# Turning the down product's output with VectorE and on-chip transfers instead of TensorE

## The chip, the cores and the metric

One core of a Trainium2 chip runs the whole program in one launch. The metric is the device time in microseconds (us), the median of several runs. PE is TensorE (PEld its weight loads), DVE is VectorE, ACT is ScalarE, POOL is GpSimd, and SP is SyncE, which computes nothing and issues most DMAs; SPq, ACTq and POOLq in the rows are an engine's instruction queue. Lines (L1348) are those of the kernel before.

## What is computed

One layer of a hybrid decoder on 544 token rows (512 prompt rows and 32 sample rows), float32. Attention and a recurrent branch are merged into x; this change concerns the end of the layer:

```
f = rmsnorm(x, g_ffn_pre)
g_, u_ = jnp.split(f @ w_gate_up, 2, axis=-1)
x = x + rmsnorm((jax.nn.silu(g_) * u_) @ w_down, g_ffn_post)
```

w_down is 2816 x 1024, and the output rows y_prompt (512 x 1024) and y_sample (32 x 1024) are token-major: one row per token, 4 KB long.

## The kernel before, in words

**The work is channel-major.** A product's output has 128 channels on the partitions and the 544 tokens along the free dimension, in two halves of 272 (256 prompt tokens and 16 sample tokens each). Every weight tile is split into a rounded part and a remainder (`w_hi` by ACT, `w_lo` by DVE), and every product is three matmuls for each k tile and half: hi by hi, lo by hi, hi by lo.

**The down stage** makes eight output tiles of 128 channels (m = 0 to 7). Each takes 22 k tiles, so 132 matmuls of 272 columns, in three chunks c of 8, 8 and 6 k tiles. The weights come through a ring of two slots. For chunk i, SP waits until the remainder of chunk i-2 is made and issues two DMAs into `w_raw` (`load`, L563); ACT waits for PE's end of chunk i-2 and copies to `w_hi` (`hi`, L1398); DVE subtracts into `w_lo` (`lo`, L1870); PE waits for that at the chunk's start (`split_ready`). When tile m is done, ACT copies it from PSUM to `yg` with the channel's norm weight (`y_evacuate`, L1792) and squares it into `ysq`; DVE adds the squares into `yacc` (`y_square`, L2354).

**The turn to token rows** is then TensorE's: `y_T` (L1343) stands in PE's instruction order behind chunk 0 of the next tile, four 128x128 transposes and one of the 32 sample columns into PSUM. It is called seven times, for tiles 0 to 6. ACT copies the result to `ytok` (`y_copy`, L1828). The last tile goes in halves: its squares and the two half tiles close the norm sums (`norm_part`, matmuls with a column of ones, L1357) and are turned by `half_T` (L1366); ACT takes the root, DVE multiplies and adds x (`ytok` L2391), and SP stores five groups of rows. `y_cols` (L537) picks a group's columns out of a channel-major buffer; before, they are 128 neighbouring columns.

**Each engine runs its own instruction list in order**, and semaphores tie the lists together. Nothing else orders the work. Two other places matter here. At the start ACT issues three DMAs (`g_row`, `bktab`, `rel33`, L1405 to L1408), and DVE's first norm waits for `g_row` alone. In the output-projection stage POOL issues `g_post`, a row of x, `g_ffn` and then twelve small DMAs (`xs`, `gs_post`, `gs_ffn`, L882 to L889), and `x1_rows` (L2131) of the first prompt group waits only for `g_post` and `g_ffn`.

Of the kernel before, what the change touches and what calls it, by code (L numbers as in the profile page):

```python
# [28 lines left out]
AP = bass.AP  # L29

P = 128
# [86 lines left out]
def program(nc, x_prompt, x_sample, cache_k, cache_v, page_table, state_conv, state_h,  # L118
# [186 lines left out]
    ytok = put("ytok", [P, TT + 1, D], where=w)  # L305
    assert w[0] <= x1_at
# [21 lines left out]
    with ExitStack() as ctx:  # L328
# [15 lines left out]
        g_in = sem("g_in")  # L344
# [57 lines left out]
        xs_in = sem("xs_in")  # L402
# [53 lines left out]
        y_free = sem("y_free")  # L456
        y_sq_last = sem("y_sq_last")
# [97 lines left out]
        def _(sp_):  # L555
# [217 lines left out]
        def _(e):  # L773
# [111 lines left out]
            for g in range(NG):  # L885
                rows = slice(TS * g, TS * g + TS)
                e.dma_start(xs[rows, :], xst[:, g * QW:(g + 1) * QW]).then_inc(xs_in, 16)
                e.dma_start(gs_post[rows, :], AP(norm_mix_post.tensor, g * QW, [[0, TS], [1, QW]])).then_inc(xs_in, 16)
                e.dma_start(gs_ffn[rows, :], AP(norm_ffn_pre.tensor, g * QW, [[0, TS], [1, QW]])).then_inc(xs_in, 16)  # L889
# [11 lines left out]
            for tt in range(TT):  # L901
                e.dma_start(x1tok[:, tt, :], x1_dram[tt * P:tt * P + P, :]).then_inc(x1_back, 16)
# [4 lines left out]
        def _(e):  # L907
# [44 lines left out]
            e.wait_ge(rel_in, 32)  # L952
# [377 lines left out]
            def down(m, odd, between=None, tail=False):  # L1330
                for c in range(3):
# [9 lines left out]
                    if c == 0 and between is not None:  # L1341
                        y_T(between, 1 - odd)

            def y_T(m, s):
                e.wait_ge(y_free, m + 3)
                e.wait_ge(yt_free, m + 1)
                for tt in range(TT):
                    e.transpose(ps[:, YT_BANK, tt * P:tt * P + P], y_cols(yg[s][:, :], tt), ident[:, :])  # L1348
                e.transpose(ps[0:TS, YT_BANK + 1, 0:P], y_cols(yg[s][:, :], TT), ident[:, :]).then_inc(yt_ready, 1)
# [4 lines left out]
            with e.Fori(0, (KD - 2) // 2) as n:  # L1354
                down(n * 2 + 1, 1, n * 2)
                down(n * 2 + 2, 0, n * 2 + 1)
# [9 lines left out]
            def half_T(h):  # L1366

                e.wait_ge(y_free, KD + 2 + h)
                e.wait_ge(yt_free, KD + h)
# [10 lines left out]
            y_T(KD - 2, 0)  # L1380
# [16 lines left out]
        def _(e):  # L1397
# [7 lines left out]
            e.dma_start(g_row[:, :], AP(norm_mix_pre.tensor, 0, [[0, P], [1, D]])).then_inc(g_in, 16)  # L1405
# [412 lines left out]
            def half_copy(h):  # L1818

                m, tts = KD - 1, slice(2 * h, 2 * h + 2)  # L1820
                e.wait_ge(yt_ready, KD + h)
# [6 lines left out]
            def y_copy(m):  # L1828
                e.wait_ge(yt_ready, m + 1)
                e.activation(ytok[:, 0:TT, bass.ds(m * P, P)], ps[:, 4, :].rearrange("p (tt c) -> p tt c", c=P), ACT.Copy)  # L1830
                e.activation(ytok[0:TS, TT, bass.ds(m * P, P)], ps[0:TS, 5, 0:P], ACT.Copy).then_inc(yt_free, 1)
# [21 lines left out]
            y_copy(KD - 2)  # L1853
# [567 lines left out]
```

## Time and profile before

| what | value |
|---|---|
| time, median of 3 runs | 792.16 us (791.99 to 793.08) |
| the profiled execution: its own time | 786.45 us |
| its span, first to last instruction | 784.7 us |
| mean granted TensorE clock | 0.996 |
| PE busy | 769.8 us (98%), 6053 matmuls |
| DVE, ACT, POOL busy | 476.7, 356.7 and 67.4 us |
| chain that ended last | PE 85%, SPq 5%, the rest 10% |

The profiled execution is one run taken by the hardware profiler; its time is not one of the three. A chain is read backwards: from the last instruction to what released it, and so on; a piece named PE is a stretch in which the chain runs through PE's instructions. In the rows, "out<-in" names the tile written and the tiles read, and a duration of an engine's instruction in ns stands as min/median/max.

### The profile page before, as it was taken

The page shows a single profiled execution, that of the slowest core. Times are in us where ns is not written, and L with a number is a line of the kernel's source. Part 1 is how long each engine was busy: PE and PEld are TensorE (multiplying, and loading weights), DVE is VectorE, ACT ScalarE, POOL GpSimd, SP SyncE. Part 2 cuts the span into 40 slices and gives each one's busy share as a digit, 9 for nine tenths or more (in the row PEclk, how much of TensorE's full clock was granted, in tenths as well). Part 3 has the DMA queues.
Part 4 walks back from the last instruction along what each step waited for, and adds up shares of the span by engine and source line. Part 5 has one row for each costly group of instructions (what it writes and reads, how often), then busy time and mean ns, then how long its engine had stood idle before and what let it go on. Part 6 is the DMA issues. An engine that isn't in the chain of part 4 may idle for free.

```text
span 784.7 us, 16426 instructions
## 1 busy us (share of the span) xinstructions
PE 769.8 (98%) x6053; PEld 729.9 (93%) x6053; DVE 476.7 (61%) x747; ACT 356.7 (45%) x618; POOL 67.4 (9%) x152
## 2 busy tenths in 40 slices
PE   9999999999999999999999999999999999999996
PEld 8888978998899899987799999999999999999995
DVE  5565746747747634784468887777877784222223
ACT  6435435525534622343456555554555563223232
POOL 4511202102102010012000000000000010000000
PEclk9999999999999999999999999999999999999998
DMA  7655556545454125525460333332233143222312
GB/s 209 183 131 116 146 117 138 148 111 137 121 134 97 54 85 162 161 76 182 167 183 12 109 108 107 107 101 83 86 104 107 53 158 105 75 89 78 98 49 114
DMA packets 180737, 90.26 MB, mean 115 GB/s; under 512 B 48773, under 2 KB 174169, under 8 KB 180698
## 3 DMA queue, kind: packets, MB, share of 16 engines
q1 hardware_dynamic: 177886, 82.67, 37.7%
q0 software_dynamic: 2576, 6.45, 2.5%
q10 hardware_dynamic: 236, 0.61, 0.3%
q8 instruction: 25, 0.41, 0.2%
q14 instruction: 14, 0.11, 0.0%
HBM read 82.89 MB, written 6.81 MB: 114 GB/s over the span
## 4 chain that ended last, share of the span: by engine, by line
PE 85%; SPq 5%; DMA 2%; ACT 2%; POOL 2%; issue 2%; DVE 1%; DVEq 0%; POOLq 0%; ACTq 0%
PE ps L1260 27%; PE ps L917 26%; PE ps L1325 17%; PE ps L1159 6%; PE ps L1229 3%; SPq L587 2%; SPq L598 1%; PE ps L1018 1%; PE ps L1032 1%; PE ps L1050 1%; DMA x_tok<-in_x_prompt_dram 1%; SPq L568 1%; SPq L605 1%; ACT x_sq L1416 1%; DMA bias_rev<-dist_shift 1%
## 5 line engine op out<-in xcount | busy, mean ns | idle before, releaser
L1873 DVE TENSOR_TENSOR w_lo<-w_raw,w_hi 128x1024 fp32r<-128x1024 f32 (+1 forms) x68 | 80.9, 1191 | 143.1 <-ACT w_hi L1402 142.8
L1402 ACT ACTIVATE w_hi<-w_raw 128x1024 fp32r<-128x1024 f32 (+1 forms) x68 | 70.0, 1031 | 131.7 <-PE ps L1325 82.6
L917 PE MATMUL ps<-xin_hi,w_hi 128*128 128x272 f32 x576 | 125.2, 296 | 1.6 <-DVE xin_lo L1896 0.9
L917 PE MATMUL ps<-xin_hi,w_lo 128*128 128x272 f32 x576 | 120.4, 288 | 0.0
L917 PE MATMUL ps<-xin_lo,w_hi 128*128 128x272 f32 x576 | 120.2, 288 | 0.0
L917 PEld LDWEIGHTS ps<-xin_hi,w_hi 128*128 128x128 f32 x576 | 90.3, 188 | 10.1 <-issue 7.6
L917 PEld LDWEIGHTS ps<-xin_lo,w_hi 128*128 128x128 f32 x576 | 90.9, 188 | 0.0
L917 PEld LDWEIGHTS ps<-xin_hi,w_lo 128*128 128x128 f32 x576 | 90.6, 189 | 0.0
L1325 PE MATMUL ps<-hid_hi,w_hi 128*128 128x272 f32 x352 | 76.0, 291 | 0.4 <-DVE hid_lo L2275 0.4
L1325 PE MATMUL ps<-hid_lo,w_hi 128*128 128x272 f32 x352 | 74.9, 287 | 0.0
L1325 PE MATMUL ps<-hid_hi,w_lo 128*128 128x272 f32 x352 | 74.9, 288 | 0.0
L1325 PEld LDWEIGHTS ps<-hid_hi,w_hi 128*128 128x128 f32 x352 | 55.9, 188 | 0.7 <-issue 0.6
L1325 PEld LDWEIGHTS ps<-hid_lo,w_hi 128*128 128x128 f32 x352 | 56.3, 188 | 0.0
L1325 PEld LDWEIGHTS ps<-hid_hi,w_lo 128*128 128x128 f32 x352 | 55.9, 188 | 0.0
L1260 PE MATMUL ps<-xq_lo,b_hi 128*128 128x272 f32 x160 | 46.6, 292 | 0.0
L1260 PE MATMUL ps<-xq_hi,a_hi 128*128 128x272 f32 x160 | 46.3, 289 | 0.3 <-DVE xq_lo L2206 0.3
L1260 PE MATMUL ps<-xq_hi,a_lo 128*128 128x272 f32 x160 | 46.4, 290 | 0.0
L1260 PE MATMUL ps<-xq_hi,c_hi 128*128 128x272 f32 x160 | 46.1, 288 | 0.1
L1260 PE MATMUL ps<-xq_lo,a_hi 128*128 128x272 f32 x160 | 46.2, 289 | 0.0
L1260 PE MATMUL ps<-xq_hi,b_hi 128*128 128x272 f32 x160 | 46.2, 288 | 0.0
L1260 PE MATMUL ps<-xq_hi,b_lo 128*128 128x272 f32 x160 | 46.1, 288 | 0.0
L1260 PE MATMUL ps<-xq_hi,c_lo 128*128 128x272 f32 x160 | 45.9, 287 | 0.0
(337 smaller groups left out, 1746.6 us busy)
## 6 DMA issues: line engine op xcount, KB each, us to landing
w_raw<-in_w_in_dram SPq DMA_DIRECT2D x72, 256.0 KB, 3.4
g_raw<-in_w_gate_up_dram SPq DMA_DIRECT2D x40, 256.0 KB, 3.7
w_raw<-in_w_down_dram SPq DMA_DIRECT2D x40, 256.0 KB, 2.8
u_raw<-in_w_gate_up_dram SPq DMA_DIRECT2D x20, 256.0 KB, 3.1
e_raw<-in_w_gate_up_dram SPq DMA_DIRECT2D x20, 256.0 KB, 4.2
kc<-in_cache_k_dram SPq DMA_DIRECT2D x64, 64.0 KB
vc<-in_cache_v_dram SPq DMA_DIRECT2D x64, 64.0 KB
wo_raw<-in_w_out_dram SPq DMA_DIRECT2D x12, 256.0 KB, 4.1
```

The source lines that it names most:

```text
L568: e.dma_start(w_raw[s][:, k0:k1, :], src[:, k0:k1, :]).then_inc(w_in_slot[s], 16)
L587: e.dma_start(kc[:, j, :], page_of(cache_k, it, j).rearrange("o t (b c) -> b (o t) c", c=BLK)).then_inc(kc_in, 16)
L598: e.dma_start(vc[:, j, :], page_of(cache_v, it, j).rearrange("o (i a) c -> a (o i) c", i=BLK)).then_inc(vc_in, 16)
L605: e.dma_start(dst, buf[BLK * a:BLK * a + BLK, :].rearrange("p (b j) -> p b j", j=BLK)).then_inc(kv_out, 16)
L917: mm = e.matmul(ps[:, bank + h, 0:HT], wt[:, kw, :], xt[:, kx, h * HT:h * HT + HT], start=first and wt is wh and xt is xh, stop=last and ( ...
L1018: mm = e.matmul(ps[:, SCORE_BANK[h], score_cols(qt)], qT[rows, qt * P:(qt + 1) * P], kT[rows, 0:(qt + 1) * P], start=True, stop=True)
L1159: mm = e.matmul(ps[:, o_bank(tt) + c, :], xt[:, k, tt * P:tt * P + P], wt[:, c * NHALF:(c + 1) * NHALF], start=k == K_ORDER[0] and xt is x ...
L1229: mm = e.matmul(ps[:, 4 * m + 2 * c + h, 0:HT], wt[:, k, :], xt[:, x, k % KQ, :], start=k == 0 and wt is wh and xt is xq_hi, stop=k == KD ...
L1260: mm = e.matmul(ps[:, bank, 0:HT], wt[:, k0 + k, :], xt[:, x, k, :], start=first and k == 0 and wt is wh and xt is xq_hi, stop=last and k ...
L1325: mm = e.matmul(ps[:, D_BANK[odd] + h, 0:HT], wt[:, k, :], x, start=first and k == ks[0] and wt is wh and not lo_x, stop=last and k == ks[ ...
L1402: e.activation((to or w_hi[s])[:, 0:k, :], w_raw[s][:, 0:k, :], ACT.Copy).then_inc(hi_done, count)
L1873: e.tensor_tensor(wl[:, 0:k, :], w_raw[s][:, 0:k, :], wh[:, 0:k, :].bitcast(F32), ALU.subtract).then_inc(lo_done, count)
```

## The change

PE no longer turns tiles 0 to 6 (`y_T`) and ACT no longer copies them (`y_copy`). ACT's evacuation writes the prompt columns of a half in another order, four instructions in place of one. DVE transposes the 32x32 blocks of `yg` into a new buffer `yz`, and twelve DMAs per tile, issued by SP behind the weight loads of the tile after next (four behind each chunk's load), carry the blocks from `yz` to `ytok`. The token a partition of `ytok` holds changes with it: groups 0 and 1 take the even and the odd tokens of the first 256, groups 2 and 3 those of the second, in the last tile's columns (`y_cols`), in the loads of x and in the stores (`token_rows`). The semaphores `g_in` and `xs_in` are merged into `rel_in` and `row_in`, and the waits are raised to the merged counts.

```diff
+    yz = [put(f"yz{i}", [P, T], where=w) for i in range(2)]
         def y_cols(buf, tt):
-            c0 = 2 * P if tt == TT else tt * P + (tt // 2) * TS
-            return buf[:, c0:c0 + (TS if tt == TT else P)]
+            if tt == TT:
+                return buf[:, 2 * P:2 * P + TS]
+            c0 = tt // 2 * (2 * P + TS)
+            return buf[:, c0:c0 + 2 * P].rearrange("p (n s) -> p s n", s=2)[:, tt % 2]
+        def token_rows(rows, tt):
+            first = tt // 2 * (2 * P) + tt % 2
+            return AP(rows.tensor, first * D, [[2 * D, P], [1, D]])
             load_down(0, 2, 0)
+            def move_y(m, s, part):
+                tile = bass.ds(m * P, P)
+                prompt = ytok[:, 0:TT, tile].rearrange("p t (d c) -> p t d c", c=BLK)
+                sample = ytok[0:TS, TT, tile].rearrange("p (d c) -> p d c", c=BLK)
+                if part == 0:
+                    count = e.to_reg(m + 1)
+                    e.wait_ge(consts, C_ZERO)
+                    e.wait_ge(y_turned, count)
+                for d in range(P // BLK):
+                    rows = slice(BLK * d, BLK * d + BLK)
+                    if part < 2:
+                        c0 = part * (2 * P + TS)
+                        e.dma_start(prompt[:, 2 * part:2 * part + 2, d, :], yz[s][rows, c0:c0 + 2 * P]).then_inc(y_moved, 16)
+                    else:
+                        e.dma_start(sample[:, d, :], yz[s][rows, 2 * P:2 * P + TS]).then_inc(y_moved, 16)
...
                     for c in range(3):
                         load_down(n * 2 + m2, c, (m2 * 3 + c) % 2)
+                        move_y(n * 2 + (m2 - 2), m2, c)
+            for c in range(3):
+                move_y(KD - 2, 0, c)
...
-                    e.dma_start(y_prompt[0, tt * P:(tt + 1) * P, :], ytok[:, tt, :]).then_inc(y_out, 16)
+                    e.dma_start(token_rows(y_prompt, tt), ytok[:, tt, :]).then_inc(y_out, 16)
...
-                e.dma_start(xs[rows, :], xst[:, g * QW:(g + 1) * QW]).then_inc(xs_in, 16)
+                e.dma_start(xs[rows, :], xst[:, g * QW:(g + 1) * QW]).then_inc(row_in, 16)
...
-                e.dma_start(x1tok[:, tt, :], x1_dram[tt * P:tt * P + P, :]).then_inc(x1_back, 16)
+                e.dma_start(x1tok[:, tt, :], token_rows(x1_dram, tt)).then_inc(x1_back, 16)
...
-                    if c == 0 and between is not None:
-                        y_T(between, 1 - odd)
...
-            y_T(KD - 2, 0)
...
-            e.dma_start(g_row[:, :], AP(norm_mix_pre.tensor, 0, [[0, P], [1, D]])).then_inc(g_in, 16)
+            e.dma_start(g_row[:, :], AP(norm_mix_pre.tensor, 0, [[0, P], [1, D]])).then_inc(rel_in, 16)
...
             def y_evacuate(m, s):
                 e.wait_ge(tile_done, m * 3 + (C_DOWN + 5))
-                e.activation(halves(yg[s][:, :]), two(D_PAIR[s]), ACT.Identity, scale=prm[:, bass.ds(m + 48, 1)])
                 e.wait_ge(ysq_used, m + 1)
+                for h in range(2):
+                    bank, c0, t0 = 2 * D_PAIR[s] + h, h * (2 * P + TS), h * HS
+                    e.activation(yg[s][:, c0:c0 + 2 * P].rearrange("p (b i) -> p i b", i=BLK),
+                                 ps[:, bank, t0:t0 + 2 * P].rearrange("p (i b) -> p i b", i=BLK),
+                                 ACT.Identity, scale=prm[:, bass.ds(m + 48, 1)])
+                    e.activation(yg[s][:, 2 * P + t0:2 * P + t0 + HS], ps[:, bank, (1 - h) * 2 * P:(1 - h) * 2 * P + HS],
+                                 ACT.Identity, scale=prm[:, bass.ds(m + 48, 1)])
                 e.activation(halves(ysq[:, :]), two(D_PAIR[s]), ACT.Square).then_inc(y_free, 1)
...
-                y_copy(m - 1)
...
-            e.wait_ge(g_in, 16)
+            e.wait_ge(rel_in, 48)
...
-                e.wait_ge(row_in, 32)
+                e.wait_ge(row_in, 224)
...
-            def y_square(m):
+            def y_square(m, s):
                 e.wait_ge(y_free, m + 3)
+                if not isinstance(m, int):
+                    e.wait_ge(y_moved, m * 192 - 176)
+                e.transpose(yz[s][:, :], yg[s][:, :]).then_inc(y_turned, 1)
                 e.wait_ge(ysq_used, m + 1)
                 e.tensor_tensor(yacc[:, :], yacc[:, :], ysq[:, :], ALU.add).then_inc(ysq_used, 1)
...
+                e.wait_ge(y_moved, 192 * (KD - 1) + 16)
                 for tt in (0, 1) if h == 0 else (2, 3, TT):
```

## Rows read from the trace of the kernel before

**Rows 1.** Busy time by engine, one down tile: engine (instructions), clock, DMA share.
```profile
657.00:674.00 17.00, 17.00 (x138) 16.99 (x138) 3.96 (x5) 4.71 (x7) 0.00 (x0) 1.00 0.29 86
```

**Rows 2.** The chain that ended last, down stage: start us, us, what.
```profile
660.51 0.44 PE ps L1348 x4
660.95 0.11 PE ps L1349
661.05 16.60 PE ps L1325 x132
...
772.18 0.79 PE ps L1362 x8
772.97 0.28 PE ps L1371 x2
...
776.00 1.27 PE ps L1362 x12
777.26 0.37 PE ps L1371 x2
```

**Rows 3.** Timeline of ACT and DVE across the end of tile 0.
```profile
655.54 0.70 ACT L1794 ACTIVATE yg<-ps,prm 128x544 f32<-128x544 f32 x1
656.14 0.61 ACT L1796 ACTIVATE ysq<-ps 128x544 f32<-128x544 f32 x1
656.81 0.72 DVE L2357 TENSOR_TENSOR yacc<-yacc,ysq 128x544 f32<-128x544 f32 x1
660.55 0.85 ACT L1402 ACTIVATE w_hi<-w_raw 128x768 fp32r<-128x768 f32 x1 [3.79 <-PE ps L1325]
661.42 0.96 DVE L1873 TENSOR_TENSOR w_lo<-w_raw,w_hi 128x768 fp32r<-128x768 f32 x1 [3.90 <-ACT w_hi L1402]
```

**Rows 4.** ACT groups by shape: count, busy us, mean ns, idle before.
```profile
L1454 ACT ACTIVATE kcT<-ps 128x512 f32<-128x512 f32 x2 | 2.3, 1130 | 7.8 <-PE ps L991 7.8
...
L1822 ACT ACTIVATE ytok<-ps 128x256 f32<-128x256 f32 x2 | 0.8, 384 | 0.1
```

**Rows 5.** Instructions on the tile kc: durations, first and last start.
```profile
L587 SPq DMA_DIRECT2D kc<-in_cache_k_dram x48: 574/1014/2863, 48.1 to 191.8; - x48
...
L1956 DVE STREAM_TRANSPOSE kcT<-kc x12: 668/687/707, 89.7 to 219.5; 128x512 f32<-128x512 f32 x12
```

**Rows 6.** Line 605, stores of turned blocks: issue durations, and landing.
```profile
L605 SPq DMA_DIRECT2D out_dram<-tok x16: 343/500/860, 99.5 to 245.1; - x16
...
DMA to landing us min/median/max: 1.9/2.3/3.3
```

**Rows 7.** Timeline of SP's queue: four issues of 512 runs of 128 bytes.
```profile
111.39 5.42 SPq L587 DMA_DIRECT2D kc<-in_cache_k_dram  x4
```

**Rows 8.** Timeline of DVE, the last multiply-adds.
```profile
773.78 2.48 DVE L2391 SCALAR_TENSOR_TENSOR ytok<-ytok,ycol,x1tok 128x1024 f32<-128x1024 f32 x2 [0.24 <-ACT ytok L1822]
...
778.41 3.66 DVE L2391 SCALAR_TENSOR_TENSOR ytok<-ytok,ycol,x1tok 128x1024 f32<-128x1024 f32 x3 [0.47 <-ACT ytok L1825]
```

**Rows 9.** Instructions on the tile rel33, at the start.
```profile
L953 PEld LDWEIGHTS ps<-bktab,rel x2: 82/84/85, 12.6 to 12.6; 33*8 33x8 f32 x2
...
L1408 ACTq DMA_DIRECT2D rel<-in_rel_bias_dram x1: 368/368/368, 2.5 to 2.5; - x1
```

**Rows 10.** Timeline of DVE, its first norm.
```profile
8.57 1.28 DVE L1888 SCALAR_TENSOR_TENSOR x_tok<-x_tok,rstd_x,g_row 128x1024 f32<-128x1024 f32 x1
```

**Rows 11.** Landing of g_row, the first DMA that ACT issues.
```profile
DMA to landing us min/median/max: 4.5/4.5/4.5
```

**Rows 12.** The last of POOL's twelve small DMAs: issue, and landing.
```profile
L889 POOL DMA_DIRECT2D gs_ffn<-in_norm_ffn_pre_dram x1: 496/496/496, 357.2 to 357.2; - x1
...
DMA to landing us min/median/max: 3.6/3.6/3.6
```

**Rows 13.** Timeline of DVE, the first x1 row.
```profile
363.19 1.28 DVE L2151 SCALAR_TENSOR_TENSOR t_buf<-ps,o_rstd,g_post 128x1024 f32<-128x1024 f32 x1
```

More of the change, by code:

```diff
@@ L343, in program @@
         rel_in = sem("rel_in")
-        g_in = sem("g_in")
         page_in = sem("page_in")
@@ L456, in program @@
         y_free = sem("y_free")
+        y_turned = sem("y_turned")
+        y_moved = sem("y_moved")
         y_sq_last = sem("y_sq_last")
@@ L886, in _ @@
                 rows = slice(TS * g, TS * g + TS)
-                e.dma_start(xs[rows, :], xst[:, g * QW:(g + 1) * QW]).then_inc(xs_in, 16)
-                e.dma_start(gs_post[rows, :], AP(norm_mix_post.tensor, g * QW, [[0, TS], [1, QW]])).then_inc(xs_in, 16)
-                e.dma_start(gs_ffn[rows, :], AP(norm_ffn_pre.tensor, g * QW, [[0, TS], [1, QW]])).then_inc(xs_in, 16)
+                e.dma_start(xs[rows, :], xst[:, g * QW:(g + 1) * QW]).then_inc(row_in, 16)
+                e.dma_start(gs_post[rows, :], AP(norm_mix_post.tensor, g * QW, [[0, TS], [1, QW]])).then_inc(row_in, 16)
+                e.dma_start(gs_ffn[rows, :], AP(norm_ffn_pre.tensor, g * QW, [[0, TS], [1, QW]])).then_inc(row_in, 16)
             x_row(1)
@@ L1328, in down_steps, with down @@
                 return mm
-            def down(m, odd, between=None, tail=False):
+            def down(m, odd, tail=False):
                 for c in range(3):
@@ L1340, in down @@
                     down_steps(c, odd, ks, c == 0 and not tail, c == 2).then_inc(tile_done, 1)
-                    if c == 0 and between is not None:
-                        y_T(between, 1 - odd)
[L1344 to L1349, printed above, removed]
             down(0, 0, tail=True)
@@ L1354, in _ @@
             with e.Fori(0, (KD - 2) // 2) as n:
-                down(n * 2 + 1, 1, n * 2)
-                down(n * 2 + 2, 0, n * 2 + 1)
+                down(n * 2 + 1, 1)
+                down(n * 2 + 2, 0)
             def norm_part(tts):
@@ L1368, in half_T @@
                 e.wait_ge(y_free, KD + 2 + h)
-                e.wait_ge(yt_free, KD + h)
+                e.wait_ge(yt_free, h + 1)
                 for tt in (0, 1) if h == 0 else (2, 3):
@@ L1820, in half_copy @@
                 m, tts = KD - 1, slice(2 * h, 2 * h + 2)
-                e.wait_ge(yt_ready, KD + h)
+                e.wait_ge(yt_ready, h + 1)
                 last = e.activation(ytok[:, tts, m * P:m * P + P],
@@ L1826, in half_copy @@
                 last.then_inc(yt_free, 1)
[L1828 to L1831, printed above, removed]
             def y_tile(n, odd):
@@ L1852, in _ @@
             hi(C_DOWN + 3 * KD - 1, (C_DOWN + 3 * KD - 1) // 2, (C_DOWN + 3 * KD - 1) % 2, DOWN_K[2])
-            y_copy(KD - 2)
             e.activation(ycol[:, 15:16], eps_col[:, :], ACT.Sqrt)
@@ L1865, in _ @@
                             (tp_free, 1), (mi_free, 1), (o_free, 1), (rg_done, 1), (kv_out, 160), (mix_free, 2),
-                            (y_free, 2), (ysq_used, 1), (yt_free, 1), (silu2, 2), (uh1_done, 2), (gh1_done, 2)):
+                            (y_free, 2), (ysq_used, 1), (yt_free, 1), (y_moved, 16), (silu2, 2), (uh1_done, 2), (gh1_done, 2)):
                 e.sem_inc(sem_, n)
@@ L1880, in _ @@
             e.memset(tiny_col[:, :], 1.0e-30).then_inc(consts_v, 1)
-            e.wait_ge(g_in, 16)
+            e.wait_ge(rel_in, 48)
             def x_norm(tt):
@@ L2141, in x1_rows @@
                 if u == TT:
-                    e.wait_ge(xs_in, 192)
+                    e.wait_ge(row_in, 224)
                     e.scalar_tensor_tensor(ts_buf[:, :], ps[:, 2, 0:QW], o_rstd[:, col], gs_post[:, :], ALU.mult, ALU.mult
@@ L2147, in x1_rows @@
                     return
-                e.wait_ge(row_in, 32)
+                e.wait_ge(row_in, 224)
                 b = 4 * (u % 2)
@@ L2363, in y_tile @@
                 down_lo(n, odd, 2)
-                y_square(m)
+                y_square(m, odd)
             for k in range(EARLY, 16):
@@ L2372, in _ @@
             down_lo(0, 0, 2)
-            y_square(0)
+            y_square(0, 0)
             with e.Fori(0, (KD - 2) // 2) as n:
@@ L2387, in _ @@
                 e.wait_ge(y_inv, h + 1)
-                e.wait_ge(yt_free, KD + h + 1)
+                e.wait_ge(yt_free, h + 2)
+                e.wait_ge(y_moved, 192 * (KD - 1) + 16)
                 for tt in (0, 1) if h == 0 else (2, 3, TT):
```

2 lines of the change are left out of this document (removed).

## The prediction

> **What bounds the kernel now.** I read the busy times of one down tile first, then the chain that ended last, then the timeline of the engines beside PE. In a down tile PE is busy for all of 17.00 us at the full granted clock (1.00, the 2.4 GHz level), with DVE at 3.96 and ACT at 4.71 us [rows 1]. A busy PE could still be a PE that is not on the path, so the chain decides: through the down stage it stays on PE without a gap, 132 product matmuls in 16.60 us, then four transposes in 0.44 and a fifth in 0.11 us, and again [rows 2]. DVE and ACT wait for PE in between (3.79 and 3.90 us before the copies of one chunk, rows 3), not PE for them. So what is taken out of PE's list in this stage shortens the time one for one, and what is laid on ACT, DVE or SP is free until it delays the next weight copy, or the last rows.
>
> **The change part by part.**
>
> *PE loses the transposes.* Each of the seven calls of `y_T` costs the chain 0.44 + 0.11 = 0.55 us [rows 2]; the other six repeat these two pieces. 7 x 0.55 = 3.85 us. The products around them keep their 16.60 us.
>
> *ACT.* `y_evacuate` was one instruction of 0.70 us [rows 3] and becomes four. The two of 128x256 write with a step of 128 bytes. Straight, 128x256 takes 0.384 us; the cache copy L1454, 128x512 with the same 128-byte step, takes 1.130 [rows 4]. So each lies between 0.38 and 1.13 us; I take 0.65, a little over half of L1454's row, which has the step and twice the columns. The two of 16 columns lie between 0 and 0.38 each; I take 0.2. Together 1.7 us (0.77 to 3.0), one more than before. `y_copy` goes. What hides the rest: ACT begins the evacuation at 655.54 and next has to copy a weight chunk at 660.55, when PE is through with the slot [rows 3]. The new evacuation ends at about 657.25 and the square (0.61) at 657.9; even by the upper end it is 659.2. Cost 0. Without that cover each microsecond would be one per tile.
>
> *DVE.* One block transpose of 128x544 is added: 128x512 took 0.687 us [rows 5], so 0.73, at most 0.75 by its longest. DVE can begin at 657.9, so the transpose ends at 658.6 and the sum of squares (0.72) at 659.4; its next weight remainder is due at 661.42 [rows 3]. It is hidden with 2 us to spare (0.7 by the upper end of ACT's). The added wait on the moves of tile m-2 has the next tile's weight remainders queued behind it, and PE behind those; but these moves are issued during tile m-1, and the wait comes at the end of tile m, about a tile (16.6 us) later. Cost 0.
>
> *SP and the transfers.* Per tile eight transfers of 256 runs of 128 bytes and four of 32 runs. No row shows an on-chip one. The nearest are the stores L605 (512 runs of 128 bytes from 32 partitions): 0.34 to 0.86 us to issue, 0.50 the median, and 1.9 to 3.3 us to landing [rows 6]. The other end is the cache load L587, also 512 runs of 128 bytes: up to 2.86 us, 1.01 the median [rows 5]. I take 0.5 us, L605 being nearest in source and run and having twice the runs. Behind the first load of a tile, SP now waits for the turned tile until 658.6 and issues four in 2 us, to 660.6. What is queued behind is the load that needs the remainder ending at 661.42 + 0.96 = 662.4 [rows 3], so no load is later. Cost 0.
>
> *The last transfers.* Tile 6 is turned last, and its twelve transfers stand in one row on SP. Tile 6 ends six tiles after tile 0, 6 x (16.60 + 0.55) = 102.9 us, so before the change its turn would end at 658.6 + 102.9 = 761.5. By then six `y_T` are gone, so 758.2. Twelve issues of 0.5 and 2.3 to landing bring 766.5. DVE's multiply-add needs them at 773.78 - 3.85 = 769.9 [rows 8], so 3.4 us are spare. Between the first two multiply-adds and the others lie another 778.41 - 776.26 = 2.15 us of idle DVE [rows 8]. Cost 0.
>
> *The last tile's columns.* `half_T` and `norm_part` now load every second column as weights, in PE pieces of 0.79, 0.28, 1.27 and 0.37 us, 2.71 in all, all on the chain [rows 2]. No row shows a weight load with a step. Lower end 0 (nothing is taken out, so no gain). The upper end is a doubling, 2.7 us. The nearest row is ACT's step: 1.130 against 2 x 0.384, so 1.47 times [rows 4], which would be 1.3 us here. But that step is 128 bytes and this one is 8. I take 0. The Trainium skill has a rule that bears on this ("SBUF — State Buffer", the note on cachelines): SBUF is read in lines of 16 bytes, and a step costs nothing while at least two accesses fall in a line, up to four fp32. The 128-byte row agrees that a wide step costs; no run here shows a narrow one. By the rule the sum is the same; it is one reason for giving this cost a small chance.
>
> *The merged semaphores.* DVE's first norm now waits for `rel33` too, which ACT issues at 2.5 us; the norm starts at 8.57 [rows 9, 10]. When `rel33` lands no row shows; PE reads it at 12.6 [rows 9], so from 0 to 4.0 us of delay. `g_row`, from the same queue, took 4.5 us [rows 11]; with that `rel33` is there at 7.0. Cost 0. The first x1 row now waits for the last of POOL's twelve small DMAs: issued at 357.2, landed 3.6 us later at 360.8, wanted at 363.19 [rows 12, 13]. Cost 0, with 2.4 us to spare.
>
> *The sum.* The profiled execution took 786.45 us, 784.7 of it span and 1.75 around it. The span becomes 784.7 - 3.85 = 780.85, its time 782.6. The runs' median is 792.16, 5.7 above the profiled one, and none of that is touched: 792.16 - 3.85 = 788.3 us.
>
> **The rivals.**
>
> *A, the stepped weight loads cost.* For it: 10 loads stand before the last products and 11 in the final chain, nothing hides them, and the 128-byte step is dear on ACT. Against it: the step is only 8 bytes. At 1.3 us the time is 789.6; at the upper 2.7 us 791.0, which is no difference worth the name.
>
> *B, the transfers block SP (slower).* One mechanism: issuing to SP's ring. For it: groups of four cache loads took up to 5.42 us, 1.36 each [rows 7]. Against it: twice the runs per issue, and L605's median of 0.50. At 1.36 the last row of twelve takes 16.3 and 3.3 to landing: 758.2 + 19.6 = 777.8, against the 772.05 up to which it is free (769.9 + 2.15), so 5.7 us later: 792.16 - 3.85 + 5.7 = 794.0. It decides, net slower, where (772.05 + 3.85 - 3.3 - 758.2)/12 = 1.2 us per issue is passed; the same 1.2 x 12 = 14.4 us leaves two of the 16.6 us of a tile for six loads, so about there the loads start to slip as well, and at L587's longest issue SP would need 34 us per tile. The Trainium skill speaks for B ("VectorE: DVE Perf Modes", The three transpose paths): a plain DMA that transposes by its access pattern is put at 19 times the slow-down when the innermost step is large. The stores of rows 6, with runs of 128 bytes, landed in 2.3 us and do not bear that out.
>
> *C, the start waits.* If `rel33` lands at PE's first use, DVE is 4.0 us late and the whole program with it: 792.3, no change. Against it: the queue holds two transfers ahead of it, and the first took 4.5 us.
>
> *D, PE meets another wait where `y_T` stood,* so the turn is gone and the time is not: 792.2. Against it: the next chunk's remainder is finished when DVE turns to the sum of squares at 656.81, and PE wants it at 660.5 [rows 2, 3].
>
> **How the numbers follow.** A difference under about 0.2%, 1.6 us, can't be told from no change here. Chances: forecast 0.70; A 0.13; B 0.06; C 0.06; D 0.05. Faster by over 0.2% means under 790.6: the forecast, and A except its upper quarter, 0.80. Within 0.2%: C, D and the rest of A, 0.14. Slower: B, 0.06. The range reaches down by 1 us for the spread of the three runs shown (1.09 us) and up to A: 787.2 to 790.8, which leaves B, C, D and A's end out.
>
> **What would show it.** Right: no PE piece between the products of two tiles, a tile of 16.6 us in place of 17.15; ACT's four evacuations within 3.0 us and done before its next weight copy; twelve issues near 0.5 us; `w_lo` as early against PE as now; the first norm at 8.6 and the first x1 row at 363.2; the four PE pieces of the end still 2.7 us together. Wrong: PE idle for DVE, SP's last transfers landing after 770, PE pieces of the end that grew, or a start that shifted.

## The result and the profile after

The changed kernel takes 784.74 us (median of 20 runs, 782.64 to 789.76), the kernel before 789.31 us (median of 20 runs, 785.33 to 793.08, the three shown ahead of the prediction among them). The ratio is 0.995, with a 95% interval of 0.9931 to 0.997: faster by 4.6 us. The forecast was 788.3 us. The forecast difference, 3.85 us, lies inside the interval (2.4 to 5.4 us); the time does not lie in the range, because the kernel before mostly does not run at 792.

The profiled execution of the changed kernel took 785.61 us, 783.4 of it span. That is 0.84 us under the one of before (786.45; its span 784.7), so the gain has to be looked for stage by stage. From PE's first product with the hidden tile (634.67 us before, 637.16 after) to the last group of multiply-adds ([rows 8]: 778.41; after: 777.15) it was 143.74 us and is 139.99: 3.75 us shorter. The changed kernel enters the stage 2.49 us later. It was 3.03 us behind at ACT's weight copy of 127.76 us (before: 124.73) and 3.07 at the first x1 row (366.26, before 363.19 [rows 13]), so the loss lies in the first 130 us; 0.58 us came back between that row and the stage.

The chain that ended last, changed kernel, down stage (start us, us, what). [rows 2] had 16.60 us of products, 0.44 and 0.11 of transposes, and so on; now all 1026 products are one piece:

```profile
641.90 128.82 PE ps L1353 x1026
770.72 0.83 PE ps L1381 x8
771.55 0.32 PE ps L1390 x2
771.88 2.28 PE ps L1353 x18
...
774.63 1.32 PE ps L1381 x12
775.95 0.43 PE ps L1390 x2
```

The four pieces that load weights by every second column (20 loads; the third piece has four more, of the sample columns, without a step) are 0.83, 0.32, 1.32 and 0.43 us, 2.90 together, where [rows 2] had 2.71. Busy times of one down tile, changed kernel (columns as in [rows 1]): PE is still full, DVE and ACT have the moved work, the DMA share rose from 0.29 to 0.45.

```profile
658.00:675.00 17.00, 17.00 (x137) 17.00 (x137) 5.09 (x6) 5.27 (x10) 0.00 (x0) 1.00 0.45 116
```

Timelines of ACT and then DVE at the end of tile 0, changed kernel. The four evacuations begin at 658.03 and the square at 659.30: they run into one another and take 1.27 us up to the square's start. Both engines are through long before the next weight chunk, for which DVE waits 2.58 us:

```profile
658.03 0.73 ACT L1815 ACTIVATE yg<-ps,prm 128x256 f32<-128x256 f32 x1
658.54 0.24 ACT L1818 ACTIVATE yg<-ps,prm 128x16 f32<-128x16 f32 x1
658.66 0.75 ACT L1815 ACTIVATE yg<-ps,prm 128x256 f32<-128x256 f32 x1
659.17 0.26 ACT L1818 ACTIVATE yg<-ps,prm 128x16 f32<-128x16 f32 x1
659.30 0.65 ACT L1820 ACTIVATE ysq<-ps 128x544 f32<-128x544 f32 x1
...
659.98 0.74 DVE L2375 STREAM_TRANSPOSE yz<-yg 128x544 f32<-128x544 f32 x1 [0.60 <-ACT ysq L1820]
660.65 0.68 DVE L2377 TENSOR_TENSOR yacc<-yacc,ysq 128x544 f32<-128x544 f32 x1
663.91 0.96 DVE L1890 TENSOR_TENSOR w_lo<-w_raw,w_hi 128x768 fp32r<-128x768 f32 x1 [2.58 <-ACT w_hi L1420]
```

The eight prompt transfers per tile, changed kernel: durations of the issue in ns, and the landing.

```profile
L775 SPq DMA_DIRECT2D ytok<-yz x56: 631/632/796, 660.9 to 765.2; - x56
...
DMA to landing us min/median/max: 2.0/2.1/2.9
```

Timeline of SP's queue through one tile and behind the loop, changed kernel:

```profile
676.08 0.97 SPq L576 DMA_DIRECT2D w_raw<-in_w_down_dram  x2
677.54 3.10 SPq L775 DMA_DIRECT2D ytok<-yz  x4
681.63 0.95 SPq L576 DMA_DIRECT2D w_raw<-in_w_down_dram  x2
682.74 2.96 SPq L775 DMA_DIRECT2D ytok<-yz  x4
688.13 0.96 SPq L576 DMA_DIRECT2D w_raw<-in_w_down_dram  x2
689.24 2.68 SPq L777 DMA_DIRECT2D ytok<-yz  x4
...
765.84 2.53 SPq L777 DMA_DIRECT2D ytok<-yz  x4
```

An issue takes 0.63 us (the estimate was 0.5), and with the space between two of them 0.75 (0.67 behind the loop, where twelve take 8.07 us). In this tile SP's issues fill 11.6 of 16.9 us. The last issue ends at 768.4; the sample transfers land within 2.2 us, so all is there by 770.6 at the latest, in time for the first multiply-add at 772.40, for which the profile names ACT and no DMA.

Where the time went: PE waited 1.82 us near 113 us (the kernel before: 1.65), and the granted clock was below 1.00 twice. PE's row behind the wait, changed kernel:

```profile
113.67 1.01 PE L1060 MATMUL ps<-ident,lgt 128*128 128x128 f32 x4 [1.82 <-DVE lgt L1992]
```

Two windows of the changed kernel, one in each of the two falls (columns as in [rows 1]; the clock is the third number from the right):

```profile
16.00:18.00 2.00, 2.00 (x11) 2.00 (x10) 2.00 (x3) 1.75 (x3) 0.00 (x0) 0.50 0.00 0
...
114.00:116.00 2.00, 2.00 (x11) 2.00 (x10) 0.86 (x2) 0.60 (x1) 0.00 (x0) 0.50 0.58 150
```

0.50 is the level of 1.2 GHz: PE is busy and starts 11 matmuls from 16 to 18 us, where the kernel before started 21. In the profile of before the clock is 1.00 in both windows. So the two profiled executions do not stand at the same level, nor do the 20 runs of each kernel.

### The profile page after: what moved, and what is told of

Its sections match the earlier page's. It is cut to its first block, busy times and chain, and to the rows that moved or that the text cites. A ratio compares the mean times of both kernels' runs of the same rounds, so it can differ in the third digit from the quotient of the medians.

```text
span 783.4 us, 16516 instructions
## 1 busy us (share of the span) xinstructions
PE 768.1 (98%) x6018; PEld 728.5 (93%) x6018; DVE 482.8 (62%) x754; ACT 357.6 (46%) x625; POOL 66.4 (8%) x152
## 4 chain that ended last, share of the span: by engine, by line
PE 88%; SPq 5%; DMA 2%; DVE 2%; issue 2%; ACT 1%; DVEq 0%; ACTq 0%
PE ps L945 28%; PE ps L1288 27%; PE ps L1353 17%; PE ps L1187 6%; PE ps L1257 3%; SPq L595 2%; SPq L606 1%; PE ps L1060 1%; PE ps L1046 1%; SPq L576 1%; DMA x_tok<-in_x_prompt_dram 1%; PE ps L1078 1%; SPq L613 1%; PE ps L1195 1%; PE ps L1120 1%
```

## The experiments

Theory: PE's list became shorter by the transposes and nothing else in the stage is late; the runs' level is set elsewhere, in the first stage, and has nothing to do with the change. Rivals: the gain is not the transposes (a clock or start effect of the change); the level belongs to the run as a whole; the prediction's B (SP) and C (start). The runs came in four groups, each on one chip, with runs of the kernel before beside them.

### First group: the change undone by parts

Both kernels unchanged, once more each.

> The kernel before, unchanged, against itself. Theory (the runs' level is set by TensorE's granted clock, which in some executions falls to the 1.2 GHz level for a few us after a gap in PE's work early in the program, in either kernel alike): ratio 1.000, times again spread over 785 to 793 us, long runs with a lower mean clock (0.991 against 0.997), and in the profile a longer span only where the clock falls in the first 130 us, the down stage the same 143.7 us from its first product to the last multiply-add. Rival (the level comes from something else, say DMA or the rest of the chip): long runs at the same clock, the extra time spread over all stages.

> The changed kernel again, on the same chip as the other three. Theory: 3.65 us under before (3.85 less 0.2 of stepped weight loads), ratio 0.9954, at equal clock; a down stage of 140.0 us against 143.7; times spread over 782 to 790. Rival (the 4.57 us between the two medians of 20 is the size of the effect): ratio 0.994 or less also at equal clock.

Measured: the kernel before 790.74 us (784.9 to 791.36, 12 runs), ratio 0.9998 [0.9973, 1.0024], the changed one 783.23 (781.69 to 787.12, 8 runs), ratio 0.9932 [0.9909, 0.9954] (a ratio on record is not always that of two medians), and the runs of the kernel before that all four of this group share 788.18 (784.98 to 792.28, 29 runs). The first of these is the same program as the last, and their medians are 2.6 us apart. As the first expectation has it, the repeat's runs of 790.5 us and more have mean clocks of 0.991 to 0.995, those under 787 us 0.996 or 0.997. The second one's ratio, 0.9954, is at the edge of the interval, and 0.9932 is what its rival forecast, but at equal clock; taking only the runs of this group with a mean clock of 0.996 or more, the two kernels stand at 786.17 us (15 runs) and 783.02 (6), 3.15 us apart, which speaks against that rival. The stage is 143.75 and 140.00 us, as in the first pair of profiles to 0.01 us; all that differs between profiles of one kernel lies ahead of it. PE's first row behind its wait in the repeat of the kernel before:

```profile
114.93 1.11 PE L1032 MATMUL ps<-ident,lgt 128*128 128x128 f32 x4 [3.82 <-DVE lgt L1975]
```

And the window around it, same kernel:

```profile
104.00:124.00 20.00, 16.18 (x102) 14.20 (x101) 8.41 (x23) 6.21 (x14) 1.10 (x2) 0.83 0.51 117
```

The transposes left out of the kernel before, with nothing in their place (896 of the 1024 output columns, set to zero by GpSimd, lack the FFN's term):

```diff
-                    if c == 0 and between is not None:
-                        y_T(between, 1 - odd)
...
-            y_T(KD - 2, 0)
...
-                y_copy(m - 1)
```

> The kernel before without the transposes of tiles 0 to 6 on PE and without ACT's copies of them; nothing takes their place, so 896 of the 1024 output columns lack the feed-forward term (POOL zeroes the buffer in the down stage). Theory (PE's list alone sets the time): 3.85 us faster than before, ratio 0.995, the same as the changed kernel but for its stepped weight loads (0.2 us): the added work of ACT, DVE, SP and the DMA engines costs nothing. Rival (the added work costs a part of the gain): this kernel is faster than the changed one by over 1 us.

Measured: 782.58 us (780.85 to 787.49), ratio 0.9944 [0.9921, 0.9968]. Its chain:

```profile
637.76 128.82 PE ps L1326 x1026
766.58 0.79 PE ps L1361 x8
```

The stage is 139.80 us, 3.95 shorter than with the transposes: that is all that PE can win here, and the changed kernel's 140.00 gets all of it but 0.2.

The transposes put back into the changed kernel (their result is not used):

```diff
+                    if c == 0 and between is not None:
+                        y_T(between, 1 - odd)
```

> The changed kernel with five transposes per tile put back on PE in the old place, their result unused; everything else of the change stays. Theory: all of the gain goes, 3.85 us over the changed kernel, ratio to before 1.000 (within 0.002), down tiles of 17.15 us. Rival (the gain is ACT's lost copy or the merged semaphores): it stays under before by 1 us or more.

Measured: 791.32 us (785.21 to 793.02), ratio to the kernel before 1.0036 [1.0012, 1.0059]. The gain is gone, with all the moved work still there:

```profile
663.47 0.44 PE ps L1362 x4
663.91 0.11 PE ps L1363
664.02 16.60 PE ps L1353 x132
...
775.15 0.83 PE ps L1390 x8
```

The stage is 143.95 us. So what the change gains in the stage is the transposes on PE. The ratio is over the 1.000, within 0.002, that was expected, and the 3.1 us by which its median stands over the kernel before's are more than its stage (0.2 us) accounts for: its profiled execution had a wait of 3.57 us at 114 us and the clock at 0.50 behind it.

### Second and third group: the level, the transfers, the start

SP's list in the first stage, kernel before: the weight load that PE's wait near 112 us hangs on is issued behind six stores. Then ACT's copy of it, which waits for its landing, and PE's row; DVE's remainder of the weights and the work queued behind that stand between.

```profile
99.52 2.60 SPq L605 DMA_DIRECT2D out_dram<-tok  x4
102.21 0.99 SPq L612 DMA_DIRECT2D out_dram<-tok  x2
103.46 1.01 SPq L568 DMA_DIRECT2D w_raw<-in_w_in_dram  x2
...
107.58 1.06 ACT L1402 ACTIVATE w_hi<-w_raw 128x1024 fp32r<-128x1024 f32 x1 [3.44 <-DMA w_raw<-in_w_in_dram]
...
112.20 0.65 PE L1032 MATMUL ps<-ident,lgt 128*128 128x128 f32 x4 [1.65 <-DVE lgt L1975]
```

The load and the copy in the repeat of the kernel before, whose PE row (114.93) is shown above:

```profile
105.27 1.01 SPq L568 DMA_DIRECT2D w_raw<-in_w_in_dram  x2
...
110.31 1.06 ACT L1402 ACTIVATE w_hi<-w_raw 128x1024 fp32r<-128x1024 f32 x1 [5.48 <-DMA w_raw<-in_w_in_dram]
```

In all eleven profiles in which PE waits here, its row begins 4.62 or 4.63 us behind the start of that copy, so the wait does hang on this load. How late it is depends on more than SP's issue. From issue to copy it takes 5.04 us here, and 4.89 to 5.65 in the three profiles with the longest waits (3.57 to 4.67 us); in the other eleven that have the stores in front of it, it takes 3.9 to 4.2. Issued at 104.63 and at 104.65 us, it left PE waiting 1.80 us in one kernel and 3.57 in another.

The six stores were moved behind that load, in both kernels (in every pass of the loop but the first):

```diff
-                        if j == 3:
-                            e.wait_ge(mi_free, it * 5 - 3)
-                            store_kv(it - 1)
...
+                    if j == 4 and not first:
+                        e.wait_ge(mi_free, it * 5 - 3)
+                        store_kv(it - 1)
```

> The kernel before, with the six stores of store_kv in the first stage moved in SyncE's list from behind the value loads of j = 3 to behind the weight load of j = 4, so that the weight load is issued some 3.6 us (six issues) earlier. Theory: the kernels' times stand at several levels (785 to 793 us for the kernel before) because TensorE waits 1.1 to 4.7 us near 115 us for that load, and the granted clock falls to 0.50 for some us afterwards in part of the runs. Then here the gap near 112 to 115 us is under 0.5 us, the clock stays at 1.00 between 104 and 122 us, the runs draw together at 785 us or below (spread under 4 us), and the median is 783 to 786, some 3 to 6 us under the kernel before. Rival: the levels come from elsewhere (the start, or the run as a whole); then the gap closes by 1 to 4 us at most and the runs still spread over 7 us.

> The changed kernel with the same move of store_kv in SyncE's list. Theory: the levels are from the first stage and have nothing to do with the change, so the difference to steady_before is the down stage's own 3.75 us (139.99 against 143.74 us): 779.5 to 782, drawn together, about 4 us under steady_before in the same job. Rival: the change itself gives 4.5 to 6 us because it alters how the clock stands; then the difference to steady_before is not 3.3 to 4.3 us.

Measured: 784.38 us (783.67 to 785.62, 12 runs) and 781.06 us (780.66 to 781.72, 6 runs), beside 785.19 (784.2 to 790.66, 17 runs) for the kernel before; ratios to it 0.9982 [0.9968, 0.9996] and 0.9943 [0.9929, 0.9957]. The kernel before with its stores moved:

```profile
100.72 0.96 SPq L568 DMA_DIRECT2D w_raw<-in_w_in_dram  x2
101.87 3.14 SPq L605 DMA_DIRECT2D out_dram<-tok  x4
...
110.87 0.63 PE L1032 MATMUL ps<-ident,lgt 128*128 128x128 f32 x4
```

The load is early, PE does not wait, the clock is 1.00 throughout 104 to 124 us, and the runs draw together: 2.0 and 1.1 us from lowest to highest, against 6.5. The two are 3.32 us apart. The first is only 0.8 us under the kernel before, where 3 to 6 had been expected, because that one was mostly low on this chip anyway; so the pair was run once more beside the changed kernel.

> The kernel before with store_kv moved behind the j = 4 weight load, once more, beside the changed kernel in the same job. Theory: whatever the level of the kernel before in this job (it was 788.2 us in the first and 785.2 us in the second), this one stays at 784.4 within 1 us with a spread under 3 us, because the wait for the weight load near 110 to 115 us, and with it the fall of the clock, is gone. Rival: its level goes with that of the kernel before (786 to 788 where that one is at 788).

> The changed kernel with the same move, once more. Theory: 781.0 us within 1 us and 3.3 to 3.8 us under the other one with that move, so that this difference is what the change itself is worth. Rival: the difference is the 4.6 to 5 us that the first two comparisons of the changed kernel with the kernel before gave.

> The changed kernel, unchanged, beside the two with the moved stores. Theory: between 781.5 and 785 us, spread over 4 us or more, above the one with the moved stores by what the wait near 112 us and the clock cost in the job. Rival: no higher than that one.

Measured: 784.21 us (783.75 to 785.32, 11 runs), 781.25 (780.85 to 781.36, 5 runs) and 781.53 (781.15 to 783.19, 5 runs), beside 785.92 (784.33 to 789.91, 15 runs). The pair stayed where it was to 0.2 us, with 2.96 us between its two, less than the 3.3 to 3.8 expected; that it would hold where the kernel before runs at 788 was not met with. The third expectation missed: the changed kernel spread over 2 us only, and in its profile PE had next to no wait there (busy 19.91 of 20 us). The kernel with both edits is 0.3 us under the changed one in this group, which 5 runs of each can hardly tell from nothing; what it has is the steadiness.

The transfers' cover: each of the eight prompt transfers of a tile issued twice, the second into a buffer that nothing reads.

```diff
+                        e.dma_start(again[:, 2 * part:2 * part + 2, d, :], yz[s][rows, c0:c0 + 2 * P]).then_inc(y_moved, 16)
```

> The changed kernel with each of the eight prompt transfers of a tile issued twice, the second into a buffer that nothing reads: 20 transfers per tile instead of 12. Theory (the transfers have cover to spare): per tile SyncE issues 16 x 0.63 + 4 x 0.53 = 12.2 us of transfers and 3 us of loads, 15.2 of the 16.6 us of a tile, so inside the loop nothing is late (products still in one piece of 128.8 us); behind the loop the last tile's transfers are issued from 760.3 to about 773.8 and land about 776, so that the first multiply-add begins 3.5 us later than at 772.4 and the last ones 1 to 2 us later: +1 to +2 us for the kernel. Rival B (SyncE blocks the weight loads): the loads come late in each tile, TensorE's products break into seven pieces again, and the time rises by 4 us or more.

Measured: 800.57 us (800.03 to 801.34, 5 runs), ratio to the kernel before 1.019 [1.0174, 1.0207]. The first theory missed: rival B is real, only further off. The expectation took 0.63 us per issue and forgot the space to the next. SP's first load in two successive tiles, this kernel:

```profile
716.58 0.96 SPq L577 DMA_DIRECT2D w_raw<-in_w_down_dram  x2
...
736.08 0.96 SPq L577 DMA_DIRECT2D w_raw<-in_w_down_dram  x2
```

The window over this tile (columns as in [rows 1]):

```profile
718.00:737.00 19.00, 17.20 (x133) 16.56 (x132) 4.76 (x5) 4.75 (x8) 0.00 (x0) 1.00 0.44 101
```

What waited for what in its down stage (us in total, times, longest):

```profile
ACT w_hi L1423 <- DMA w_raw<-in_w_down_dram: 66.6, 14, 6.5
...
DVE ytok L2415 <- DMA ytok<-yz: 6.2, 1, 6.2
```

A tile now takes SP 19.5 us, PE needs 16.6, so ACT waits for weights in each tile, PE idles, and the multiply-adds wait another 6.2 us for the last row. The stage is 157.33 us against 140.01 in the profile of the next kernel, in the same group; a part of that is the granted clock, which was 0.57 from 776 to 780 us. Twelve transfers took 8.74 us in the tile of the changed kernel shown above, its three loads 2.9, the least spaces between them about 1.1: by this estimate some 4 us of a tile are left, or five transfers more.

The merged semaphore of the start: `g_row` counted on its own again.

```diff
-            e.dma_start(g_row[:, :], AP(norm_mix_pre.tensor, 0, [[0, P], [1, D]])).then_inc(rel_in, 16)
+            e.dma_start(g_row[:, :], AP(norm_mix_pre.tensor, 0, [[0, P], [1, D]])).then_inc(y_out, 16)
```

> The changed kernel with the row of the first norm (g_row) counted by a semaphore of its own again, so that VectorE's first norm does not wait for the three loads together and rel33's landing near 8.4 us does not hold the first reciprocal. Theory: the merged semaphore costs nothing, since TensorE waits for later rows anyway: same time within 0.2%, the first reciprocal of the norm no later than 8.47 us. Rival C: the merged start wait costs up to 0.7 us each launch, and the time falls by 0.3 to 0.7 us; or a few tenths of a us there decide whether the clock falls near 15 us, and then the median falls by 1.5 to 2 us.

Measured: 781.5 us (780.9 to 782.91, 6 runs), ratio 0.9951 [0.9936, 0.9966]: no lower than the changed kernel was in the third group (0.9949). VectorE's first reciprocal ahead of the first norm, here:

```profile
8.38 0.16 DVE L1903 RECIPROCAL rstd_x<-rstd_x 128x1 f32<-128x1 f32 x1 [5.64 <-ACT rstd_x L1437]
```

and in the changed kernel:

```profile
8.47 0.16 DVE L1903 RECIPROCAL rstd_x<-rstd_x 128x1 f32<-128x1 f32 x1 [5.74 <-DMA rel<-in_rel_bias_dram]
```

`rel33` does land last, but 0.1 us after what DVE waits for anyway. Rival C, with its 4 us, is out; whether that 0.1 us has to do with the clock's fall near 15 us, which this expectation also named, is not shown.

The step of two columns: the last tile's columns taken in a row (its values then stand in rows of other tokens).

```diff
-            return buf[:, c0:c0 + 2 * P].rearrange("p (n s) -> p s n", s=2)[:, tt % 2]
+            return buf[:, c0 + tt % 2 * P:c0 + tt % 2 * P + P]
```

> The changed kernel with the columns of the last tile taken in a row instead of every other one, so that TensorE's last 21 weight loads read without a step; the last tile's values then stand in rows of other tokens. Theory: the step of 8 bytes is what made the four last pieces of TensorE 2.90 us instead of 2.71, so here they are 0.79, 0.28, 1.27 and 0.37 us again. Rival: it is not the step, and they stay at 0.83, 0.32, 1.32 and 0.43 us.

Measured: 781.14 us (one run). The four pieces are those of [rows 2] again, 2.71 us, and the stage is 139.79, so the step's price is 0.19:

```profile
766.50 0.79 PE ps L1381 x8
767.29 0.28 PE ps L1390 x2
...
770.33 1.27 PE ps L1381 x12
771.60 0.37 PE ps L1390 x2
```

### Fourth group: the load made late, and the time outside the span

The kernel before with the load held back by 64 waits for something long done, again in every pass of the loop but the first:

```diff
+                        if j == 4 and not first:
+                            for _ in range(64):
+                                e.wait_ge(page_in, 16)
```

> The kernel before with 64 waits on a semaphore that has long come put into SyncE's list ahead of the j = 4 weight load of the first stage: at some 50 ns each (the trace's register operations on SyncE take 46 to 48 ns) the load is issued about 3 us later. Theory: the level of the kernel before is set by how late this load is; TensorE's wait near 112 us is then 4 us or more in every execution, the granted clock falls to 0.50 behind it, and the kernel runs at 789 to 793 us, the level of the three runs shown ahead of the prediction, on a chip where the kernel before itself runs at 785 to 786. Rival: the wait grows by 3 us but the clock stays at 1.00 and the time rises by 3 us at most (788 to 789); or the load has slack and nothing changes.

Measured: 791.12 us (786.16 to 792.38; six of the seven runs are between 789.69 and 792.38), beside 784.73 (784.11 to 790.97, 11 runs) for the kernel before; ratio 1.0074 [1.0046, 1.0101]. The profiled execution is the one low run of the seven, 786.16:

```profile
100.23 0.99 SPq L612 DMA_DIRECT2D out_dram<-tok  x2
103.89 1.01 SPq L568 DMA_DIRECT2D w_raw<-in_w_in_dram  x2
...
112.44 0.65 PE L1035 MATMUL ps<-ident,lgt 128*128 128x128 f32 x4 [1.29 <-DVE lgt L1978]
```

The stores end at 101.22 and the load comes 2.67 us later, where the kernel before leaves 0.26 between them, so 2.4 us were added. But in this execution SP had come early, so that PE waited 1.29 us and the clock stayed at 1.00: "4 us or more in every execution" is refuted. For the six runs without a profile their mean granted clock, 0.991 to 0.995 against 0.997 here, says that it fell somewhere in the run. 2.4 us of added delay cost 6.4 us at the median, more than twice the delay: a level of 791 can be made by holding this load back. The later passes were held back too; the profile shows no wait of PE in them, and the other six runs have no profile.

Three kernels for the time outside the span, which is 1.75 to 1.82 us in the five profiles of the kernel before and of its variants in the first three groups, and 2.11 to 2.21 in the nine of the changed one's (over all runs 1.74 to 1.85 and 2.11 to 2.23). The kernel before with 100 more instructions on SP, ahead of the final stores:

> The kernel before with 100 waits on a semaphore that has long come in SyncE's list ahead of the final stores, where SyncE waits for VectorE anyway: as many instructions more as the changed kernel has (16526 against 16426 and 16516). It asks where the time outside the span comes from, 1.75 to 1.82 us in five profiled executions of the kernel before and its variants, 2.11 to 2.21 in eight of the changed one. Theory: it goes with the length of the instruction lists (the instruction queue's 0.11 and 0.12 MB); then 2.1 to 2.2 us here. Rival: it goes with what the change does at the end or with its transfers; then 1.75 to 1.82 us.

The changed kernel with plain final stores (the prompt's rows of y in the places of other tokens):

> The changed kernel with the final stores of y going to consecutive rows instead of every other row; the prompt's rows of y then stand in the places of other tokens. Theory (length of the lists): outside the span 2.1 to 2.2 us as in the changed kernel. Rival: the stores by every other row end later than the span shows, and here it is 1.75 to 1.82 us. SyncE's issue of a store 6.16 us per four instead of 6.29, if the step of the rows is what it took 0.13 us for.

The changed kernel without its transfers (the columns they fill are zero, and lack the FFN's term):

> The changed kernel with VectorE's turn kept but the twelve transfers per tile left out, and the 896 output columns they fill set to zero by GpSimd, so that these lack the FFN's term. Theory (transfers hidden): the down stage takes 139.8 to 140.1 us, as with them; if they cost TensorE or the multiply-adds anything it is shorter than 139.8. Outside the span: 2.1 to 2.2 us if that belongs to the stores' step or to the changed start, 1.75 to 1.82 if it belongs to the transfers or to the length of the lists, which is as before without them.

Measured, as time less span: 786.54 - 784.7 = 1.84, 780.82 - 778.7 = 2.12, and 782.48 - 780.7 = 1.78 us. The first of these did not have the 16526 instructions that were meant, but 16476 by its page; the kernel with the late load has 16522, more than the changed one's 16516, and 1.76 to 1.82 us in its seven runs. So it is not the length of the lists, and not the rows' step; it goes with the on-chip transfers, by one run without them. It does not go with their number (2.16 with 20 per tile). Without them the stage takes 139.99 us (634.42 to 774.41), as with them: the twelve transfers cost nothing in the stage. The plain stores' issue stayed at 6.28 us, so the 0.13 over the kernel before is not the rows' step either.

## Why the prediction was wrong, step by step

**PE, right.** 7 x 0.55 = 3.85 us was forecast; leaving the transposes out gives 3.95, and the changed kernel's products are one piece, so rival D, another wait in the same place, is out. The products lose another 0.14 us around the seven places (21.10, six of 16.6 and 8.29 in the repeat with the transposes put back).

**ACT and DVE, right.** 1.27 us for the four evacuations (estimate 1.7, upper end 3.0). Each took longer than estimated (0.73 and 0.75 for 0.65, 0.24 and 0.26 for 0.2), but they overlap, which the sum did not have; that it came out on the safe side is luck. The block transpose took 0.745 (0.73, at most 0.75). Both are hidden behind 2.58 us of waiting for the next chunk.

**SP and the last transfers, right in the result, tight in the reason.** 0.63 us per issue and 0.75 with the space between two, for an estimate of 0.5; the last landing by 770.6 for a first multiply-add at 772.40 (forecast: 766.5 for 769.9). The stage began 2.49 us later than in the profile of before, so the multiply-add came on the forecast time, the last landing up to 1.6 us behind it, and 1.8 us were spare for 3.4. Rival B put its deciding point at 1.2 us per issue; by the run with 20 transfers it begins sooner, near 1 us per issue at twelve (16.6 us of a tile less the 4 to 4.75 that loads and spaces took there, by twelve). The Trainium skill's rule that spoke for B ("VectorE: DVE Perf Modes", The three transpose paths) puts a plain DMA that transposes by its access pattern at 19 times the hardware's DMA transpose where the innermost destination step is large. These transfers do not meet that condition, nor do the stores of [rows 6]: they move runs of 128 bytes and landed in 2.1 us. No run here has the transpose that the rule compares with, so it is neither borne out nor refuted.

**The stepped weight loads, mis-sized.** 0 was taken, 0.19 measured. It is a seventh of rival A's 1.3. The loads with a step are 10 in either place; the prediction has 11 in the second. The Trainium skill ("SBUF — State Buffer", the note on cachelines) has such a step free as long as two accesses fall in a line; here 2.71 became 2.90 us, so for TensorE's weight loads it was nearly, not quite, free.

**The merged semaphores, right.** 0.1 us at the first norm. `rel33` landed near 8.4 and not at 7.0. The start's 4 us of rival C did not come. In the changed kernel the last of POOL's twelve DMAs was issued at 360.27, the first x1 row came at 366.26, and no wait for them is shown.

**The sum, wrong; this is the step that failed:** "The runs' median is 792.16, 5.7 above the profiled one, and none of that is touched". It took the three runs' level for the kernel's. Over 20 runs the kernel before stands at 789.31, in the four groups at 784.7 to 788.2, and at 790.74 in the repeat. The profiled execution's 786.45 would have been no better to start from: 782.6 lies 2.1 us under the result. Of the 3.56 us between forecast and result 2.85 are this (792.16 - 789.31), and 0.71 are the difference, 4.57 for 3.85. Where the level is made is now known: in PE's wait near 112 us for one weight load, which SP issues behind six stores. In the profiles without the stores moved, as that load goes out between 101.7 and 105.3 us, PE waits from nothing to 4.7 us. Behind waits of 3.57, 3.82 and 4.67 us and once behind 1.82 the granted clock was 0.50 for some us; behind those of 0.26 to 1.80 and of 1.89 us it stayed. Moving the stores takes the spread away (beside a kernel before at 785 to 786), holding the load back brings 790 to 792. That this alone separates the runs of 785 from those of 792 is likely, since no profile shows the runs at 792 themselves; the repeat at 791.12 us is the nearest, with 3.82 us of wait and the clock at 0.83 through 20 us. Three things stay open: why SP comes to the load up to 3.6 us sooner or later, why the load then took up to 1.7 us longer in three profiles, and why the clock fell near 15 us in the one profile of the changed kernel. "5.7 above the profiled one" stood in the table ahead of the prediction; asking what such a difference is made of would have led to that wait of 1.65 us. (The range's upper end, 790.8, is worked out from no term: A is 789.6, its end 791.0.)

**The time outside the span, wrong.** 1.75 was carried over; it is 2.15 with the transfers, 0.38 more, by a cause that the runs narrow down to their presence and no further.

At one level the change is therefore worth 3.95 - 0.20 - 0.38 = 3.37 us. The pairs with the stores moved measured 3.32 and 2.96. The unchanged kernels are 3.7 to 5.0 us apart in the four comparisons (the start with its own semaphore taken as the changed kernel in one): the rest is how many runs of either stood high, and that the change makes these rarer is not shown. The forecast difference of 3.85 us lies in the measured interval partly by luck: the interval is 3 us wide, and of the 4.57 in its middle some 1.2 are not the change's parts.

## What to carry to other kernels

Where the profiled execution and the median of a few runs are further apart than the effect, find the place where they differ before adding or subtracting anything; a wait that varies from run to run can cost more than twice its length if the clock falls behind it (6.4 us for 2.4 here). On a stage whose chain is one engine's list, work taken from that list comes back one for one, and what is moved to a queue is to be counted with the space between two issues and against the whole of what that queue carries. To measure such an edit, take out the variation first (here by moving six stores) and compare the two steadied kernels.

## What the runs showed of the hardware that was not expected

- ACT's instructions with short rows overlap: two evacuations of 128x256 with a 128-byte step, 0.73 and 0.75 us, and two of 128x16, 0.24 and 0.26 us, took 1.27 us in all up to the next instruction; each began 0.12 to 0.51 us after the one before it.
- DMA transfers on the chip, from one partition layout to another in runs of 128 bytes, took 0.63 us to issue, 0.12 to 0.14 us to the next in the loop, and landed in 2.1 us.
- The time outside the span is 1.74 to 1.85 us without such transfers and 2.11 to 2.23 with 84 of them in the kernel; with 140 it is no longer (2.16).
- 2.4 us of added delay ahead of a weight load cost 6.4 us at the median, with the mean granted clock at 0.991 to 0.995 in six of seven runs (0.997 in the other).
- Matmul weight loads of 128x128 by every second fp32 column took 197 ns, 190 to 192 without the step.
